# The down product's seven partial products in another order, with the row halves exchanged

## The chip, the cores and the metric

The kernel runs on one core of a Trainium2 chip, in one launch. The metric is the time on the device in microseconds, the median of several runs. Engines go by their names: TensorE (PE in the profile), VectorE (DVE), ScalarE (ACT), GpSimd (POOL) and the queue of SyncE (SP), which issues most transfers.

## The reference, cut to what matters

Two blocks follow each other on x of 1024 tokens by 1024 columns, all in float32. The change lies at the end of the first block, in the second product of its feed-forward layer, and what follows it is the norm that opens the second block:

```
x = x + merged @ w_o
h = rmsnorm(x, ln2_g)
x = x + (silu(h @ w_ffn_gate) * (h @ w_ffn_up)) @ w_ffn_down     # 2816 hidden columns
x = rmsnorm(x, final_g)
...
h = rmsnorm_2(x, norm1_w)
p = h @ w_in
```

## The kernel before

Every float32 product is made from three matmuls (the helper at lines 428 to 430): each operand is split into a high half, which ScalarE writes, and a low half, the difference, which VectorE writes, and the products high by high, high by low and low by high are summed.

The **down product** (function `feed_forward`) takes the activations, 1024 tokens by 2816, from DRAM and multiplies them by `w_ffn_down`, 2816 by 1024. It is done by a scheme of seven products in place of eight: tokens, hidden columns and output columns are each cut into two halves, and seven products of half-size sums and differences replace the eight quarter products. The products go by the numbers 1 to 7. Each has NK = 11 steps of 128 hidden columns, so that there are 77 steps, run in the order of the list `PRODUCTS`; `steps[e]` is the product and the block of step e. A step goes through five engines:

- SP loads the raw blocks (function `load`): for products 1 to 4 and 6 two pieces of 256 KB (128 by 512 floats each), for 5 and 7 three pieces, 1 MB in all. There are FF_RAW = 4 raw buffers, so the load of a step waits for both low halves of the step four before.
- VectorE makes the sums of a step (`down_sums`, lines 1639 to 1655): two for products 5, 6 and 7, one for 3 and 4, none for 1 and 2. Products 5 and 6 write them into a kept area, from which 6, 3 and 4 read.
- ScalarE writes the high halves of the two operands (`down_high`, lines 1549 and 1554) into one of FF_SLOTS = 7 slots, which is free when TensorE has done the step seven before.
- VectorE writes the two low halves (`down_low`, lines 1660 and 1662). In its program the sums of step e + 1 stand before the low halves of step e.
- TensorE does 12 matmuls of 128 by 128 by 512, three for each of the four token tiles of the half, into four PSUM banks (`down`). The products take the bank groups 0 to 3 and 4 to 7 in turn. Where a product is one of `OPENS` it starts its banks anew, else it goes on adding to what they hold.

When a product has ended, VectorE adds its four banks to the rows of x (`add`, line 1672) in one or two quarters, reading the bank and leaving it as it is. These **adds** stand in VectorE's program behind the low halves of the third step (f = 2) of the next product. TensorE waits, before it writes a bank for a product of position 2 or later, for the adds that read it (`s_add`, counted by `added_before`).

The last four steps are held back (HELD = 4): TensorE waits for the low halves of all 77 steps, then does the four steps tile by tile, and VectorE adds each tile as it comes.

The norms of the next stage begin in this one. For the first four of the eight token tiles, ScalarE measures the rows (lines 236 and 238), VectorE scales them (lines 279 and 281), ScalarE measures again and VectorE inverts (line 288). They stand between the steps of product 7, since the first half of the tokens is complete after the adds of product 3. Tiles 4 and 5 follow after the last adds, 6 and 7 in the next stage.

The order of all work is written out by hand, engine by engine, with semaphores.

Of the kernel before, what the change touches and what calls it, by code (L numbers as in the profile page):

```python
# [17 lines left out]
ALU = mybir.AluOpType  # L18
# [1292 lines left out]
def feed_forward(nc, A, x_tm, x_rows, hl, scr, first, s_add, tail, rows, done):  # L1311
# [13 lines left out]
    N = len(seq)  # L1325
    at = {qp: n for n, qp in enumerate(seq)}
    HT, NK, HELD = tiles // 2, NF // 2, 4
    PRODUCTS = (2, 1, 5, 6, 3, 7, 4)
    OPENS = (2, 1, 5, 4)
    NE = len(PRODUCTS) * NK  # L1330
    A_SUMS, B_SUMS = (5, 6, 3, 7), (5, 6, 7, 4)
    loads_of = {2: 2, 1: 2, 5: 3, 6: 2, 3: 2, 7: 3, 4: 2}
    steps = [(PRODUCTS[e // NK], e % NK) for e in range(NE)]
    loads_by = lambda e: 16 * sum(loads_of[steps[n][0]] for n in range(e % FF_RAW, e + 1, FF_RAW))
    sums_before = lambda e: sum((steps[n][0] in A_SUMS) + (steps[n][0] in B_SUMS) for n in range(e))
    added_before = [0, 4, 8, 12, 16]
    with ExitStack() as ctx:
        c = Core(nc, ctx)
        ring, stage, sums_t, T = first.ring, first.stage, first.sums, first.T
# [58 lines left out]
        @block.sync  # L1398
        def _(sp):
            def store(q):  # L1400
                sp.wait_ge(s_act, q + 1)
                if q == 0:
                    sp.wait_ge(s_even, 1)
                sp.dma_start(scr.act[q], act_f[q % 2][:]).then_inc(s_ast[q % 2], 16)

            def act_load(e, piece, f, r):
                if f >= NK or e < 2 * NK:
                    sp.wait_ge(s_ast[f % 2], 16 * (f // 2 + 1))
                sp.dma_start(act_raw[e % FF_RAW][:, piece], scr.act[f][:, r * HALF:(r + 1) * HALF]).then_inc(s_raw[e % FF_RAW], 16)

            def down_load(e, piece, f, h):
                sp.dma_start(down_raw[e % FF_RAW][:, piece], wd_v[:, f, h * HALF:(h + 1) * HALF]).then_inc(s_raw[e % FF_RAW], 16)

            def load(e):
                p, f = steps[e]
                b = e % FF_RAW
                if e >= FF_RAW:
                    sp.wait_ge(s_dlo, 2 * (e - FF_RAW) + 2)
                elif e == 1:
                    product_done(sp, at[NF - 1, 6])  # L1420
                elif e == 2:
                    product_done(sp, N - 1)
                if p == 2:
                    act_load(e, 0, f + NK, 0)
                    down_load(e, 0, f + NK, 0)
                elif p == 1:
                    act_load(e, 0, f, 0)
                    down_load(e, 0, f, 0)
                elif p == 5:
                    act_load(e, 0, f, 1)  # L1430
                    act_load(e, 1, f + NK, 1)
                    sp.dma_start(down_raw[b][:].rearrange("p h n -> p (h n)"), wd_v[:, f, :]).then_inc(s_raw[b], 16)
                elif p == 6:
                    act_load(e, 0, f, 0)
                    down_load(e, 0, f + NK, 1)
                elif p == 3:
                    act_load(e, 0, f + NK, 0)
                    down_load(e, 0, f + NK, 1)
                elif p == 7:
                    sp.dma_start(act_raw[b][:].rearrange("p r n -> p (r n)"), scr.act[f]).then_inc(s_raw[b], 16)  # L1440
                    down_load(e, 0, f + NK, 1)
                    down_load(e, 1, f, 1)
                else:
                    act_load(e, 0, f + NK, 1)
                    down_load(e, 0, f + NK, 0)

            for q in range(2, NF):
                if q > 2:
                    low_done(sp, at[q - 2, 4])
                    sp.wait_ge(s_sum, sums[q - 2, 3])  # L1450
                else:
                    sp.wait_ge(s_lo, PLAIN)
                for n in range(2):
                    sp.dma_start(stage[:, q % 2, n], first.w_v[n][:, :, q, :]).then_inc(loaded[q % 2], 16)
                if q >= 3:
                    store(q - 3)
            for q in range(NF - 3, NF - 1):
                store(q)
            load(0)
            load(1)  # L1460
            store(NF - 1)
            load(2)
            for e in range(3, NE):
                if e == 6:
                    norm_loads(sp)
                    sp.wait_ge(s_ast[0], 16 * (NF // 2))
                    sp.wait_ge(s_ast[1], 16 * (NF // 2))
                if 6 <= e < 6 + tiles:
                    t = e - 6
                    if t >= 2:  # L1470
                        sp.wait_ge(s_xr[t % 2], 16 * (t // 2))
                    sp.dma_start(x_tm[:, t], x_rows[t * P:(t + 1) * P, :]).then_inc(s_xr[t % 2], 16)
                load(e)
            sp.wait_ge(s_dlo, 2 * NE)
            for n in range(rows.NS):
                sp.dma_start(rows.stage[:, n], rows.w[0][:, n]).then_inc(rows.s_w[n], 16)
# [29 lines left out]
        def _(act):  # L1506
# [72 lines left out]
            silu(NF - 1, 1, s_c12, NF - 1)  # L1579
            for e in range(2, NE):  # L1580
                down_high(e)
                t = e - 5 * NK - 3
                if 0 <= t < HT:
                    measure_first(act, t)
                if 2 <= t < HT + 2:
                    measure(act, t - 2)
# [6 lines left out]
        def _(dve):  # L1593
            v = nc.vector
# [37 lines left out]
            def down_sums(e):  # L1632
                p, f = steps[e]
                b = e % FF_RAW
                a0, a1, b0, b1 = act_raw[b][:, 0], act_raw[b][:, 1], down_raw[b][:, 0], down_raw[b][:, 1]
                if p in A_SUMS:
                    dve.wait_ge(s_raw[b], loads_by(e))
                if p == 5:
                    v.tensor_tensor(act_sum[:, f], a0, a1, ALU.add).then_inc(s_dsum, 1)
                elif p == 6:  # L1640
                    v.tensor_tensor(act_sum[:, f], act_sum[:, f], a0, ALU.subtract).then_inc(s_dsum, 1)
                elif p == 3:
                    v.tensor_tensor(a0, a0, act_sum[:, f], ALU.subtract).then_inc(s_dsum, 1)
                elif p == 7:
                    v.tensor_tensor(a0, a0, a1, ALU.subtract).then_inc(s_dsum, 1)
                if p in B_SUMS:
                    dve.wait_ge(s_raw[b], loads_by(e))
                if p == 5:
                    v.tensor_tensor(down_sum[:, f], b1, b0, ALU.subtract).then_inc(s_dsum, 1)
                elif p == 6:  # L1650
                    v.tensor_tensor(down_sum[:, f], b0, down_sum[:, f], ALU.subtract).then_inc(s_dsum, 1)
                elif p == 7:
                    v.tensor_tensor(b0, b0, b1, ALU.subtract).then_inc(s_dsum, 1)
                elif p == 4:
                    v.tensor_tensor(b0, down_sum[:, f], b0, ALU.subtract).then_inc(s_dsum, 1)
# [8 lines left out]
            def add(j, i):  # L1664
                p = PRODUCTS[j]
                dve.wait_ge(s_d, (j + 1) * NK if j < 6 else NE - HELD + i + 1)
                if p in (2, 5):
                    t = i if p == 2 else HT + i
                    dve.wait_ge(s_xr[t % 2], 16 * (t // 2 + 1))
                for r, h in {2: [(0, 0)], 1: [(0, 0)], 5: [(1, 1)], 6: [(0, 1)], 3: [(0, 1)], 7: [(1, 0), (1, 1)], 4: [(1, 0)]}[p]:  # L1670
                    dst = x_tm[:, HT * r + i, h * HALF:(h + 1) * HALF]
                    v.tensor_tensor(dst, dst, banks[:, 4 * (j % 2) + i], ALU.subtract if p == 4 else ALU.add).then_inc(s_add, 1)

            dve.wait_ge(first.s_hi, 2)
            first.ahead_low(1)
# [23 lines left out]
            for e in range(2, NE):  # L1699
# [4 lines left out]
                if j and f == 2:  # L1704
                    for i in range(HT):
                        add(j - 1, i)
                t = e - 5 * NK - 4
                if 0 <= t < HT:
                    norm_x(dve, t)
                if 2 <= t < HT + 2:  # L1710
# [13 lines left out]
        def _(pe):  # L1724
# [45 lines left out]
            def down(e, i):  # L1770
                s, (p, f) = e % FF_SLOTS, steps[e]
                tok = slice(i * P, (i + 1) * P)
                return mm3(nc, banks[:, 4 * (e // NK % 2) + i], (first.act_hl[s][:, 0, tok], first.act_hl[s][:, 1, tok]),
                           (first.down_hl[s][:, 0], first.down_hl[s][:, 1]), p in OPENS and f == 0, f == NK - 1, further=True)

            freed = [None, None, (s_c21, NF - 2), (s_c12, NF - 2), (s_c11, NF - 2), (s_c11, NF - 1), (s_c21, NF - 1), (s_c12, NF - 1)]
            for e in range(NE - HELD):
                j, f = divmod(e, NK)
                pe.wait_ge(s_dlo, 2 * e + 2)
                for i in range(HT):  # L1780
                    if f == 0 and j < 2 and freed[4 * j + i]:
                        pe.wait_ge(*freed[4 * j + i])
                    elif f == 0 and j >= 2:
                        pe.wait_ge(s_add, added_before[j - 2] + i + 1)
                    last = down(e, i)
                last.then_inc(s_d, 1)
            pe.wait_ge(s_dlo, 2 * NE)
# [2395 lines left out]
def program(nc, A, out):  # L4183
    T, KT = A.x.shape[1] // P, A.x.shape[2] // P
    with ExitStack() as ctx:
# [18 lines left out]
        with ExitStack() as mixers:  # L4204
# [5 lines left out]
            with nc.sbuf_tensor("x_rows2", [P, T, KT * P], F32) as x_tm:  # L4210
                kept = hidden.loaded + [hidden.s_hi, hidden.s_lo, hidden.s_diff, hidden.s_gained]
                done = [s for s in USED if not any(s is k for k in kept)]
                with ExitStack() as second:
# [2 lines left out]
                    late.s_diff, late.small_at = c.sem("n3_differences"), nc.sbuf_base  # L4216
                    spot = lambda t: slice((t % 2 * T // 2 + t // 2) * P, (t % 2 * T // 2 + t // 2 + 1) * P)
                    parts = norm_parts(nc, c, "n3", x_tm, A.norm1_w_2[0], hl, x_out=scr.x4, row_gain=A.final_g,
                                       x_ready=lambda eng, t: eng.wait_ge(s_add, 17 + t if t < T // 2 else 29 + t - T // 2), late=late,
                                       put=lambda a, t: (hl[:, a, :, spot(t)], lambda ap: ap),  # L4220
                                       gained_free=lambda eng, t: eng.wait_ge(late.s_diff, 4 * (t // 2 + 1)))
                    late.s_stored, late.s_finished, late.s_gained, late.end = c.s_stored, c.s_finished, c.s_gained, nc.sbuf_base
# [41 lines left out]
```

## Time and profile before

| | us |
|---|---|
| median of 3 runs | 3307.98 |
| lowest and highest | 3306.47, 3314.58 |
| the profiled execution's own time | 3301.15 |
| its span, first to last instruction | 3298.8 |
| the down product in it, first to last matmul start | 1355.7 to 1576.9 |

Times in rows are microseconds from the start of the span unless marked ns. Matmuls are pipelined: a matmul's row is longer than the distance to the next row, and the distance of the starts is what it costs. A bracket at the end of a row of a timeline is the idle time ahead of it and the work that ended it. A row with x4 merges four instructions. "Granted clock" (PEclk) is the share of TensorE's full clock, 1.00 or 0.50 for 2.4 or 1.2 GHz.

### The profile page before, as it was taken

How to read it: one execution, taken by the hardware profiler on the slowest of the kernel's cores; microseconds unless marked ns; L12 is line 12 of the kernel's file. 1: busy time of each engine (PE TensorE's matmuls, PEld its weight loads, DVE VectorE, ACT ScalarE, POOL GpSimd, SP SyncE). 2: the span in 40 equal slices, each digit the busy share in tenths (PEclk: the TensorE clock that was granted, in tenths of full speed). 3: DMA queues.
4: the chain of work that ended last, by engine and by line, in shares of the span. 5: the costliest groups of instructions: out<-in, count | busy, mean ns of one | idle time of the engine just before them, and what ended most of it. 6: DMA issues, size and time to landing. Idle time of an engine off the chain costs nothing. (4 is left out here: it accounts for less than half of the span.)

```text
span 3298.8 us, 38615 instructions
## 1 busy us (share of the span) xinstructions
PE 3028.2 (92%) x13778; PEld 2480.0 (75%) x13778; DVE 2192.5 (66%) x2709; ACT 1618.9 (49%) x2341; POOL 680.6 (21%) x553
## 2 busy tenths in 40 slices
PE   6999999899989999999899999979878669999994
PEld 4777777687878888787688886767667558888883
DVE  6668677634354554589477775359566489999995
ACT  6554444411343333345444443345344258888883
POOL 4222222100132222000322220144132111111100
PEclk9999999999999999999899999989989879999997
DMA  3222222442322222577353343343253169999995
GB/s 91 71 84 78 85 85 83 160 128 83 128 74 86 77 90 83 201 268 238 112 121 102 103 113 111 110 185 115 77 168 115 61 249 394 393 385 379 380 373 225
DMA packets 386896, 533.37 MB, mean 162 GB/s; under 512 B 68240, under 2 KB 268944, under 8 KB 385712
## 3 DMA queue, kind: packets, MB, share of 16 engines
q1 hardware_dynamic: 368064, 480.80, 42.3%
q0 software_dynamic: 18672, 50.49, 4.1%
q8 instruction: 95, 1.56, 0.2%
q14 instruction: 65, 0.53, 0.0%
HBM read 458.71 MB, written 89.26 MB: 166 GB/s over the span
## 5 line engine op out<-in xcount | busy, mean ns | idle before, releaser
L3791 DVE TENSOR_TENSOR h_hl<-ex_stage,h_hl 128x1024 fp32r<-128x1024 f32 x256 | 304.5, 1219 | 37.7 <-ACT h_hl L3787 36.0
L3787 ACT ACTIVATE h_hl<-ex_stage 128x1024 fp32r<-128x1024 f32 x256 | 271.6, 1061 | 87.5 <-PE ex_ps_d L430 28.1
L428 PE MATMUL m_ps<-m_t,m_ring 128*128 128x512 f32 x432 | 173.5, 402 | 13.5 <-DVE m_sga L842 5.0
L430 PE MATMUL m_ps<-m_t,m_ring 128*128 128x512 f32 x432 | 170.0, 394 | 0.0
L429 PE MATMUL m_ps<-m_t,m_ring 128*128 128x512 f32 x432 | 169.8, 393 | 0.0
L3791 DVE TENSOR_TENSOR ex_w_hl<-ex_stage,ex_w_hl 128x1024 fp32r<-128x1024 f32 x128 | 155.1, 1233 | 5.4 <-ACT ex_w_hl L3787 5.3
L687 ACT ACTIVATE m_ring<-m_sums 128x512 fp32r<-128x512 f32 x108 | 67.7, 628 | 167.0 <-POOL m_sums L663 112.8
L3787 ACT ACTIVATE ex_w_hl<-ex_stage 128x1024 fp32r<-128x1024 f32 x128 | 134.9, 1055 | 23.6 <-DMA ex_stage<-in_exp_w_gate_dram 12.0
L1603 DVE TENSOR_TENSOR ff_ring<-ff_stage,ff_ring 128x512 fp32r<-128x512 f32 x63 | 60.5, 960 | 109.1 <-ACT ff_ring L1517 108.4
L428 PE MATMUL ff_ps<-ff_t_high,ff_ring 128*128 128x512 f32 x336 | 130.8, 389 | 0.9 <-DVE ff_up_odd L1622 0.9
L430 PE MATMUL ff_ps<-ff_t_high,ff_ring 128*128 128x512 f32 x336 | 130.7, 389 | 0.0
L429 PE MATMUL ff_ps<-ff_t_low,ff_ring 128*128 128x512 f32 x336 | 130.7, 389 | 0.0
L428 PE MATMUL ff_ps<-ff_down_hl,ff_act_hl 128*128 128x512 f32 x308 | 121.7, 395 | 7.6 <-DVE ff_down_hl L1662 7.6
L808 DVE TENSOR_TENSOR m_ring<-m_stage,m_ring 128x512 fp32r<-128x512 f32 x81 | 57.7, 712 | 96.7 <-ACT m_ring L687 96.4
L429 PE MATMUL ff_ps<-ff_down_hl,ff_act_hl 128*128 128x512 f32 x308 | 121.0, 393 | 0.0
L430 PE MATMUL ff_ps<-ff_down_hl,ff_act_hl 128*128 128x512 f32 x308 | 120.8, 392 | 0.0
L808 DVE TENSOR_TENSOR m_ring<-m_sums,m_ring 128x512 fp32r<-128x512 f32 x108 | 91.8, 851 | 41.8 <-ACT m_ring L687 39.9
L428 PE MATMUL ff_ps<-h_hl,ff_ring 128*128 128x512 f32 x284 | 111.3, 392 | 6.0 <-PEq L1138 6.0
L428 PE MATMUL m_ps<-h_hl,m_ring 128*128 128x512 f32 x248 | 102.5, 413 | 10.2 <-PEq L346 4.2
L429 PE MATMUL ff_ps<-h_hl,ff_ring 128*128 128x512 f32 x284 | 111.2, 392 | 0.0
L430 PE MATMUL ff_ps<-h_hl,ff_ring 128*128 128x512 f32 x284 | 111.0, 391 | 0.0
L428 PE MATMUL n_turned<-pc_t_high,pc_ring 128*128 128x512 f32 x272 | 106.5, 392 | 2.8 <-DVE pc_x L2353 2.8
(638 smaller groups left out, 9255.1 us busy)
## 6 DMA issues: line engine op xcount, KB each, us to landing
ex_stage<-in_exp_w_gate_dram SPq DMA_DIRECT2D x128, 512.0 KB, 5.3
ex_stage<-in_exp_w_up_dram SPq DMA_DIRECT2D x128, 512.0 KB, 5.3
ex_stage<-in_exp_w_down_dram SPq DMA_DIRECT2D x128, 512.0 KB, 5.3
m_stage<-in_w_in_dram SPq DMA_DIRECT2D x56, 512.0 KB, 4.8
ff_act_raw<-scratch_act SPq DMA_DIRECT2D x77, 256.0 KB, 3.3
ff_down_raw<-in_w_ffn_down_dram SPq DMA_DIRECT2D x77, 256.0 KB, 4.3
pc_stage<-in_w_in_dram SPq DMA_DIRECT2D x36, 512.0 KB, 5.3
ff_stage<-in_w_ffn_gate_dram SPq DMA_DIRECT2D x22, 512.0 KB, 3.8
```

What stands on the lines that cost most here:

```text
L428: nc.tensor.matmul(out, w_hl[0], x_hl[0], start=first, stop=False, skip_group_check=further)
L429: nc.tensor.matmul(out, w_hl[0], x_hl[1], start=False, stop=False, skip_group_check=further)
L430: return nc.tensor.matmul(out, w_hl[1], x_hl[0], start=False, stop=last, skip_group_check=further)
L687: nc.scalar.activation(ring[:, slot(n), 0], block_of[p](q), ACT.Copy).then_inc(s_hi, 1)
L808: v.tensor_tensor(ring[:, slot(n), 1], block_of[p](q), f32(ring[:, slot(n), 0]), ALU.subtract).then_inc(s_lo, 1)
L1603: v.tensor_tensor(ring[:, slot(n), 1], block_of[p](q), f32(ring[:, slot(n), 0]), ALU.subtract).then_inc(s_lo, 1)
L3787: nc.scalar.activation(w_hl[u][:, 0], stage[:, s], ACT.Copy).then_inc(s_hi, 1)
L3791: nc.vector.tensor_tensor(w_hl[u][:, 1], stage[:, slot(e, u)], f32(w_hl[u][:, 0]), ALU.subtract).then_inc(s_lo, 1)
```

## The change

The products run in the order 2, 1, 5, 6, 7, 4, 3 instead of 2, 1, 5, 6, 3, 7, 4. The bank groups are written out: products 2, 5 and 4 use banks 0 to 3 and 1, 6, 7 and 3 use banks 4 to 7; product 3 opens its banks anew instead of adding to those of 5. So product 5 is added to x by itself in two quarters, and 3 is added alone. The halves of the token rows change places: loads take the other half of the act blocks, the adds go to the other rows, and the x rows are loaded with tiles 4 to 7 first. Tiles 0 to 3 are now complete after the adds of product 4, and their norms stand between the steps of product 3, the last. There are 36 adds instead of 32. TensorE's first step of product 7 waits for the adds of product 6, which are in the banks that it goes on adding to.

```diff
-    PRODUCTS = (2, 1, 5, 6, 3, 7, 4)
-    OPENS = (2, 1, 5, 4)
+    PRODUCTS, GROUP = (2, 1, 5, 6, 7, 4, 3), (0, 1, 0, 1, 1, 0, 1)
+    OPENS = (2, 1, 5, 4, 3)
...
-    A_SUMS, B_SUMS = (5, 6, 3, 7), (5, 6, 7, 4)
+    A_SUMS, B_SUMS = (5, 6, 7, 3), (5, 6, 7, 4)
...
-    added_before = [0, 4, 8, 12, 16]
+    added_before = [(0, 1), (4, 1), (16, 1), (8, 2), (20, 2)]
...
                 elif p == 5:
-                    act_load(e, 0, f, 1)
-                    act_load(e, 1, f + NK, 1)
+                    act_load(e, 0, f, 0)
+                    act_load(e, 1, f + NK, 0)
...
-                    t = e - 6
-                    if t >= 2:
-                        sp.wait_ge(s_xr[t % 2], 16 * (t // 2))
+                    n, t = e - 6, (e - 6 + HT) % tiles
+                    if n >= 2:
+                        sp.wait_ge(s_xr[t % 2], 16 * (n // 2))
...
-                t = e - 5 * NK - 3
+                t = e - 6 * NK - 3
                 if 0 <= t < HT:
                     measure_first(act, t)
...
                 elif p == 7:
-                    v.tensor_tensor(a0, a0, a1, ALU.subtract).then_inc(s_dsum, 1)
+                    v.tensor_tensor(a0, a1, a0, ALU.subtract).then_inc(s_dsum, 1)
...
-                for r, h in {2: [(0, 0)], 1: [(0, 0)], 5: [(1, 1)], 6: [(0, 1)], 3: [(0, 1)], 7: [(1, 0), (1, 1)], 4: [(1, 0)]}[p]:
-                    dst = x_tm[:, HT * r + i, h * HALF:(h + 1) * HALF]
-                    v.tensor_tensor(dst, dst, banks[:, 4 * (j % 2) + i], ALU.subtract if p == 4 else ALU.add).then_inc(s_add, 1)
+                for r, h in {2: [(0, 0)], 1: [(0, 0)], 5: [(1, 1), (0, 1)], 6: [(0, 1)], 7: [(1, 0), (1, 1)], 4: [(1, 0)], 3: [(0, 1)]}[p]:
+                    dst = x_tm[:, HT * (1 - r) + i, h * HALF:(h + 1) * HALF]
+                    v.tensor_tensor(dst, dst, banks[:, 4 * GROUP[j] + i], ALU.subtract if p == 4 else ALU.add).then_inc(s_add, 1)
...
-                t = e - 5 * NK - 4
+                t = e - 6 * NK - 4
                 if 0 <= t < HT:
                     norm_x(dve, t)
...
                     elif f == 0 and j >= 2:
-                        pe.wait_ge(s_add, added_before[j - 2] + i + 1)
+                        pe.wait_ge(s_add, added_before[j - 2][0] + added_before[j - 2][1] * (i + 1))
...
-                                       x_ready=lambda eng, t: eng.wait_ge(s_add, 17 + t if t < T // 2 else 29 + t - T // 2), late=late,
+                                       x_ready=lambda eng, t: eng.wait_ge(s_add, 29 + t), late=late,
```

## Rows read from the trace of the kernel before

**Rows 1.** The page's head and its first part: busy time of each engine.

```profile
span 3298.8 us, 38615 instructions
...
PE 3028.2 (92%) x13778; PEld 2480.0 (75%) x13778; DVE 2192.5 (66%) x2709; ACT 1618.9 (49%) x2341; POOL 680.6 (21%) x553
```

**Rows 2.** Windows: stretch, length, PE, PEld, DVE, ACT, POOL busy, PEclk, DMA share, GB/s.

```profile
1453.00:1483.00 30.00, 30.00 (x134) 24.86 (x133) 28.30 (x47) 14.48 (x24) 0.00 (x0) 1.00 0.64 209
...
1513.00:1544.00 31.00, 30.14 (x131) 24.25 (x130) 30.65 (x54) 23.60 (x45) 0.00 (x0) 1.00 0.79 274
```

**Rows 3.** Waits, 1355 to 1577.5: who for whom, us in total, times, longest.

```profile
PE ff_ps L428 <- DVE ff_down_hl L1662: 7.6, 4, 4.4
...
ACT n_square L236 <- DVE x_rows L281: 5.7, 4, 2.7
```

**Rows 4.** Timeline of ScalarE in product 7: measurement, high halves, measurement.

```profile
1517.70 1.05 ACT L236 ACTIVATE n_square<-x_rows 128x1024 f32<-128x1024 f32 x1
...
1519.08 0.62 ACT L1549 ACTIVATE ff_act_hl<-ff_act_raw 128x512 fp32r<-128x512 f32 x1
...
1520.12 1.05 ACT L236 ACTIVATE n_square<-x_rows 128x1024 f32<-128x1024 f32 x1
```

**Rows 5.** Timeline of VectorE: adds of 5, first sum of 3, adds of 6.

```profile
1454.65 2.48 DVE L1672 TENSOR_TENSOR x_rows<-x_rows,ff_ps 128x512 f32<-128x512 f32 x4
1457.04 0.69 DVE L1641 TENSOR_TENSOR ff_kept_sums<-ff_kept_sums,ff_act_raw 128x512 f32<-128x512 f32 x1
...
1473.90 0.69 DVE L1643 TENSOR_TENSOR ff_act_raw<-ff_act_raw,ff_kept_sums 128x512 f32<-128x512 f32 x1
...
1483.08 2.48 DVE L1672 TENSOR_TENSOR x_rows<-x_rows,ff_ps 128x512 f32<-128x512 f32 x4 [1.02 <-PE ff_ps L430]
```

**Rows 6.** Timeline of TensorE: first matmuls of steps 44, 55, 66 and 73.

```profile
1482.88 0.39 PE L428 MATMUL ff_ps<-ff_down_hl,ff_act_hl 128*128 128x512 f32 x1
...
1512.80 0.39 PE L428 MATMUL ff_ps<-ff_down_hl,ff_act_hl 128*128 128x512 f32 x1
...
1544.23 0.39 PE L428 MATMUL ff_ps<-ff_down_hl,ff_act_hl 128*128 128x512 f32 x1
...
1566.12 0.50 PE L428 MATMUL ff_ps<-ff_down_hl,ff_act_hl 128*128 128x512 f32 x1 [1.81 <-DVE ff_down_hl L1662]
```

**Rows 7.** Timeline of VectorE: first sums of steps 29 and 55, adds of 3.

```profile
1433.97 0.69 DVE L1639 TENSOR_TENSOR ff_kept_sums<-ff_act_raw 128x512 f32<-128x512 f32 x1 [1.03 <-DMA ff_down_raw<-in_w_ffn_down_dram]
...
1501.67 0.69 DVE L1645 TENSOR_TENSOR ff_act_raw<-ff_act_raw 128x512 f32<-128x512 f32 x1 [1.80 <-DMA ff_down_raw<-in_w_ffn_down_dram]
...
1513.22 2.47 DVE L1672 TENSOR_TENSOR x_rows<-x_rows,ff_ps 128x512 f32<-128x512 f32 x4
```

**Rows 8.** Timeline of SP's queue: first issues for steps 29, 44 and 55.

```profile
1428.15 0.80 SPq L1409 DMA_DIRECT2D ff_act_raw<-scratch_act  x2
...
1469.19 0.34 SPq L1409 DMA_DIRECT2D ff_act_raw<-scratch_act  x1
...
1495.02 0.32 SPq L1440 DMA_DIRECT2D ff_act_raw<-scratch_act  x1
```

**Rows 9.** Timeline of TensorE after two idle times: first and last slow matmul.

```profile
931.20 0.77 PE L428 MATMUL ff_ps<-h_hl,ff_ring 128*128 128x512 f32 x1 [6.01 <-PEq L1138]
...
934.75 0.41 PE L430 MATMUL ff_ps<-h_hl,ff_ring 128*128 128x512 f32 x1
...
1365.72 0.80 PE L428 MATMUL ff_ps<-ff_down_hl,ff_act_hl 128*128 128x512 f32 x1 [4.37 <-DVE ff_down_hl L1662]
...
1371.79 0.39 PE L430 MATMUL ff_ps<-ff_down_hl,ff_act_hl 128*128 128x512 f32 x1
```

**Rows 10.** Timeline of VectorE: last low half of 65, adds of 7, last of 76.

```profile
1539.49 0.68 DVE L1662 TENSOR_TENSOR ff_down_hl<-ff_down_raw,ff_down_hl 128x512 fp32r<-128x512 f32 x1
...
1546.37 4.86 DVE L1672 TENSOR_TENSOR x_rows<-x_rows,ff_ps 128x512 f32<-128x512 f32 x8
...
1565.38 0.68 DVE L1662 TENSOR_TENSOR ff_down_hl<-ff_down_raw,ff_down_hl 128x512 fp32r<-128x512 f32 x1
```

More of the change, by code:

```diff
@@ L1423, in load @@
                 if p == 2:
-                    act_load(e, 0, f + NK, 0)
+                    act_load(e, 0, f + NK, 1)
                     down_load(e, 0, f + NK, 0)
                 elif p == 1:
-                    act_load(e, 0, f, 0)
+                    act_load(e, 0, f, 1)
                     down_load(e, 0, f, 0)
                 elif p == 5:
-                    act_load(e, 0, f, 1)
-                    act_load(e, 1, f + NK, 1)
+                    act_load(e, 0, f, 0)
+                    act_load(e, 1, f + NK, 0)
                     sp.dma_start(down_raw[b][:].rearrange("p h n -> p (h n)"), wd_v[:, f, :]).then_inc(s_raw[b], 16)
                 elif p == 6:
-                    act_load(e, 0, f, 0)
+                    act_load(e, 0, f, 1)
                     down_load(e, 0, f + NK, 1)
                 elif p == 3:
-                    act_load(e, 0, f + NK, 0)
+                    act_load(e, 0, f + NK, 1)
                     down_load(e, 0, f + NK, 1)
@@ L1443, in load @@
                 else:
-                    act_load(e, 0, f + NK, 1)
+                    act_load(e, 0, f + NK, 0)
                     down_load(e, 0, f + NK, 0)
@@ L1667, in add @@
                 if p in (2, 5):
-                    t = i if p == 2 else HT + i
-                    dve.wait_ge(s_xr[t % 2], 16 * (t // 2 + 1))
-                for r, h in {2: [(0, 0)], 1: [(0, 0)], 5: [(1, 1)], 6: [(0, 1)], 3: [(0, 1)], 7: [(1, 0), (1, 1)], 4: [(1, 0)]}[p]:
-                    dst = x_tm[:, HT * r + i, h * HALF:(h + 1) * HALF]
-                    v.tensor_tensor(dst, dst, banks[:, 4 * (j % 2) + i], ALU.subtract if p == 4 else ALU.add).then_inc(s_add, 1)
+                    dve.wait_ge(s_xr[i % 2], 16 * (i // 2 + 1 if p == 2 else (HT + i) // 2 + 1))
+                for r, h in {2: [(0, 0)], 1: [(0, 0)], 5: [(1, 1), (0, 1)], 6: [(0, 1)], 7: [(1, 0), (1, 1)], 4: [(1, 0)], 3: [(0, 1)]}[p]:
+                    dst = x_tm[:, HT * (1 - r) + i, h * HALF:(h + 1) * HALF]
+                    v.tensor_tensor(dst, dst, banks[:, 4 * GROUP[j] + i], ALU.subtract if p == 4 else ALU.add).then_inc(s_add, 1)
             dve.wait_ge(first.s_hi, 2)
@@ L1772, in down @@
                 tok = slice(i * P, (i + 1) * P)
-                return mm3(nc, banks[:, 4 * (e // NK % 2) + i], (first.act_hl[s][:, 0, tok], first.act_hl[s][:, 1, tok]),
+                return mm3(nc, banks[:, 4 * GROUP[e // NK] + i], (first.act_hl[s][:, 0, tok], first.act_hl[s][:, 1, tok]),
                            (first.down_hl[s][:, 0], first.down_hl[s][:, 1]), p in OPENS and f == 0, f == NK - 1, further=True)
```

## The prediction

> **What bounds the kernel now.** I read the page first: TensorE is busy 92% of the span [rows 1], so a change counts as far as it moves TensorE's next matmul. Then the stage of the down product, by windows: in the window that is mostly product 6, VectorE is busy 28.30 of 30.00 us, nearly as full as TensorE [rows 2]. Then the waits: inside the stage TensorE waited only for VectorE's low halves, 7.6 us in four waits [rows 3]. Last the timelines: a step (12 matmuls) takes TensorE 2.72 us, (1512.80 - 1482.88) / 11, and a matmul a twelfth of it, 0.227 [rows 6]. So TensorE sets the pace and VectorE runs a few steps ahead of it; what is to be seen is where that lead runs out.
>
> I number steps 0 to 76, eleven to a product. Four VectorE operations in a row take 1457.04 - 1454.65 = 2.39 us, and I use 0.60 us for each [rows 5]. VectorE's program gives a step its two low halves and one sum (products 3, 4) or two (5, 6, 7): 1.8 or 2.4 us. The adds of a finished product stand behind the low halves of the next product's third step.
>
> **Parts that cost nothing.** The exchanged row halves and the exchanged operands of product 7's act sum leave every count and size alone; act is loaded from the other half of the same blocks, and the x rows in another order on the same SP queue, at the same steps. Product 4 opens banks 0 to 3, whose reader (the adds of product 5) has ended a whole product before; product 3 opens banks 4 to 7 eight steps after product 7's adds were issued. Uncovered, either would cost one add, 0.7 us. All hidden.
>
> **Product 5 added in two places.** Four more adds, 4 x 0.60 = 2.4 us, at step 35, before the adds end. The low halves of step 36 are the third and fourth operation from 1457.04 on and so ended at 1459.5; now 1461.9. TensorE wanted step 36 eight steps before 1482.88, at 1461.1 [rows 5, 6], so it waits 0.8 us (1.0 with the slow first interval after a stop). This is swallowed by what comes next, because step 44 is set by VectorE alone. VectorE stays 2.4 us later, for product 6 ran without waits for data.
>
> **Product 7 straight after 6, on the same banks.** Before, product 3 stood between and the adds of 6 had 30 us. Now step 44 may not write bank 4 before VectorE has added it, and that add stands behind the low halves of step 46. The least price, if VectorE is already waiting there: the add began 1483.08 - 1482.88 = 0.20 us after TensorE could go on [rows 5, 6], lasts 0.68, and TensorE starts 0.06 after a release, 1566.12 less 1565.38 + 0.68 [rows 6, 10]: 0.94, with the slow first interval 1.05 us. The other three adds keep ahead of their banks (0.60 against 0.68 us of matmuls).
>
> But VectorE is not there. Its first sum of step 44 began at 1473.90 [rows 5]; with the four adds, 1476.3. To the adds it has four steps of four operations, 16 x 0.60 = 9.6 us, since 7 has two sums where 3 had one: 1485.9. And product 7 loads three pieces, 1 MB, for each step, where 3 loads half. A load may start only when the step four before it is split: for step 44 that was 1469.19, now 1471.6 [rows 8]. From such an issue to the sum that waited for it the trace shows 1433.97 - 1428.15 = 5.8 us after a lull and 1501.67 - 1495.02 = 6.65 us at the old start of 7 [rows 7, 8]. I take 6.2, between them, for the queue is emptier than at the second: 1477.8. From the first sum of 7 to the adds the old place took 1513.22 - 1501.67 = 11.55 us, with its waits for loads [rows 7]: 1489.35. The add and its release, 0.74: TensorE starts step 44 at 1490.1 instead of 1482.88, **+7.2 us**. Ends: no load is waited for, 1485.9 + 0.74, +3.8; the longer load, +7.7.
>
> The Trainium skill (DMA: Bandwidth & Descriptors, Anatomy of one DMA — SWDGE (gpsimd) path) gives about 2.0 us plus bytes over 436 GB/s for one DMA. By it 1 MB takes 4.4 us, an estimate from that page, and load 44 would be there at 1476.0, before VectorE asks: the +3.8 in place of the +7.2. The trace's 5.8 and 6.65 us for the three pieces speak against it [rows 7, 8].
>
> **The clock.** TensorE stands for some 6 us there. After an idle time of 4.37 us it ran at 1.2 GHz, 14 intervals in 1371.79 - 1365.72 = 6.07 us where 14 x 0.227 = 3.17 do: 2.9 lost. After 6.01 us idle, 8 intervals took 3.55 instead of 1.81: 1.7 lost [rows 9]. After 1.81 us [rows 6] it lost none. I take 2.3, between the two: **+2.3 us**; ends 0 and 2.9.
>
> **Products 7 and 4 afterwards.** VectorE, done with the adds at 1491.8, has split step 47 at 1494.2, where TensorE wants it at 1490.1 + 3 x 2.72 + 2.3 = 1500.6: a lead of 6.4 us. While its loads bind, a step of 7 takes (11.55 - 2.4) / 3 = 3.05 us, 0.33 more than TensorE's, so over the seven steps left the lead falls by 2.3 and holds. In product 4 VectorE waits for TensorE, adds eight (4.8 us, as at 1546.37 [rows 10]) and must have split step 58 within 0.2 + 4.8 + 1.8 = 6.8 us of TensorE's start of step 55, which needs it after 3 x 2.72 = 8.2. So this product runs at full pace, 29.9 us, where the sixth in order now takes 1544.23 - 1512.80 = 31.4 [rows 6], since the norms of the first four tiles lie in it: **-1.5 us**.
>
> **The norms, one product later.** They now lie in the last product, behind the adds of 4, and TensorE's last four steps wait for the low halves of step 76. Before, adds, norms and eight steps with two sums took 1540.17 (1539.49 and its 0.68) less 1513.22 = 26.95 us. Eight sums fall away: 22.15. TensorE thus starts step 73 at 0.20 + 22.15 + 0.06 = 22.4 us after step 66; it is 1566.12 - 1544.23 = 21.9 now, with eight adds and no norms [rows 6, 7, 10]. **+0.5 us**; up to +2.0 with two waits for loads, and no less than 0.4, as VectorE was busy 30.65 of 31.00 us in that window [rows 2]. The chain from the last matmul to the next stage is the same.
>
> **Sum:** 7.2 + 2.3 - 1.5 + 0.5 = +8.5 us. Against the profiled execution, span 3298.8 and own time 3301.15: 3307.3 and 3309.7. The median shown lies 6.8 above that execution: 3307.98 + 8.5 = **3316.5 us**. Own range +6 to +11.
>
> **Rivals.**
> A, short wait at full clock: loads come in time. For it: the DMA queues are only two thirds busy in product 6, as the window shows 0.64 [rows 2]. Against: both loads of 1 MB in [rows 7] were waited for. 3.8 - 1.5 + 0.5 = +2.8, 3310.8; with the clock lost, +4.5 to +5.7. Chance 0.13.
> This is the case that the rule of the Trainium skill named above would give.
> B, not slower: VectorE already stands at the adds of 6 when TensorE ends it, as it did before, with 1.02 us to spare [rows 5]. Then 1.05 - 1.5 + 0.5 = +0.05, and with the wait at step 36 +1.0. It decides at 1483.9: adds that begin by then make the change free. Against it stand 4.8 us of added operations alone. 3308 to 3309, chance 0.08.
> C, ScalarE becomes the bound of the last product: a measurement takes it 1519.08 - 1517.70 = 1.38 us and a pair of high halves 1520.12 - 1519.08 = 1.04 [rows 4]; eight and seven of them are 18.3 us, not far under VectorE's 22. Before, ScalarE waited 5.7 us in four waits for the normed rows [rows 3]; if half falls on VectorE, it adds 2.8 to the sum: +11.3, 3319.3. Against: VectorE was full in product 7, so it did not wait for ScalarE there [rows 2]. Chance 0.09.
> My own case has 0.70.
>
> **Numbers.** 0.3% is 9.9 us, about what a measurement of this kernel can tell. My own case comes to +9.6 with the longer load and the longer lost clock, and to +11.1 with loads waited for in the last product as well; 0.27 of its 0.70 lie above 9.9. With C slower has 0.36; faster only from B and A with the scatter of the runs (8 us between lowest and highest), 0.06; within, 0.58. Range 3308.5 to 3321.5: B's lower end is left out, A and C are in, with 2 us for scatter above C.
>
> **What would show it.** Adds of product 6 some 6 us after TensorE ends it; one idle time of TensorE of 5 to 7 us there, released by an add; 1.2 GHz behind it; a short wait at step 36; none in product 4; about 3.4 us at step 73; 36 adds. The prediction is wrong if the adds of 6 begin at once, if the loads of 7 land within 5 us, or if the waits in the last product come to over 6 us.

## The result: 0.2% slower, by a wait at the start of product 7 and the lower clock behind it

Twelve timed runs of each kernel on the same chips gave a median of 3315.06 us with the change (3310.3 to 3322.8) against 3307.5 without it (3303.9 to 3314.6). The ratio is 1.0020, interval 1.0011 to 1.0029, which is +6.6 us with an interval of +3.6 to +9.6; the medians themselves lie 7.6 us apart. The forecast was +8.5 and 3316.5 us.

The page of the changed kernel, its head and its first part, against [rows 1]:

```profile
span 3314.9 us, 38619 instructions
...
PE 3035.2 (92%) x13778; PEld 2485.7 (75%) x13778; DVE 2200.9 (66%) x2713; ACT 1618.5 (49%) x2341; POOL 681.4 (21%) x553
```

This execution's own time is 3316.73 us, against 3301.15. Its span is 16.1 us longer than that of the execution before, more than twice what the runs show, so the first thing is to cut off what doesn't belong to the change. TensorE's timeline of the stage does that, first matmuls of steps 0, 36, 44, 55, 66 and 73, with the last one ahead of step 44 and the last of the stage:

```profile
1354.34 0.39 PE L428 MATMUL ff_ps<-ff_down_hl,ff_act_hl 128*128 128x512 f32 x1
...
1461.72 0.50 PE L428 MATMUL ff_ps<-ff_down_hl,ff_act_hl 128*128 128x512 f32 x1 [1.32 <-DVE ff_down_hl L1662]
...
1483.42 0.39 PE L430 MATMUL ff_ps<-ff_down_hl,ff_act_hl 128*128 128x512 f32 x1
1488.63 0.77 PE L428 MATMUL ff_ps<-ff_down_hl,ff_act_hl 128*128 128x512 f32 x1 [4.82 <-DVE x_rows L1671]
...
1520.96 0.39 PE L428 MATMUL ff_ps<-ff_down_hl,ff_act_hl 128*128 128x512 f32 x1
...
1550.88 0.39 PE L428 MATMUL ff_ps<-ff_down_hl,ff_act_hl 128*128 128x512 f32 x1
...
1573.28 0.50 PE L428 MATMUL ff_ps<-ff_down_hl,ff_act_hl 128*128 128x512 f32 x1 [3.20 <-DVE ff_down_hl L1662]
...
1584.11 0.39 PE L430 MATMUL ff_ps<-ff_down_hl,ff_act_hl 128*128 128x512 f32 x1
```

From its first matmul to its last the stage takes 1584.11 - 1354.34 = 229.77 us; before, it took 221.19. So the stage itself costs **+8.6 us**. It began 1.4 us earlier here, and the other 9 us come behind it, where both kernels run the same instructions. The timed runs of one and the same kernel spread over 11 to 12.5 us. From the last matmul of the stage to the end of the span the profiled executions of all the kernels below take between 1721.7 and 1733.2 us; with the products in the old order it was 1721.9 us before and 1731.5 with product 5 in two places. So those 9 us are no more than this part varies by itself, and are not a price of the new order. From here on I give distances from the first matmul of step 0, which keeps what lies ahead of the stage out of every comparison.

| | step 44 | 44 to 55 | 55 to 66 | 66 to 73 | 73 to last | sum |
|---|---|---|---|---|---|---|
| before [rows 6] | 127.14 | 29.92 | 31.43 | 21.89 | 10.81 | 221.19 |
| changed | 134.29 | 32.33 | 29.92 | 22.40 | 10.83 | 229.77 |
| difference | +7.15 | +2.41 | -1.51 | +0.51 | +0.02 | +8.58 |
| forecast | +7.2 | +2.3 | -1.5 | +0.5 | 0 | +8.5 |

0.5 us of the +7.15 is older than the changed part: step 33 already began at 97.74 against 97.22. VectorE also reached the adds of 5 later, by 1.1 us; what that means for the +7.15 is said in the part on the prediction.

The windows of the changed kernel: most of product 6; the start of product 7; all of 7; product 4; product 3, the last. The columns are those of [rows 2].

```profile
1452.10:1482.00 29.90, 28.58 (x126) 23.33 (x125) 29.03 (x48) 12.35 (x20) 0.00 (x0) 1.00 0.64 221
...
1488.60:1493.80 5.20, 5.17 (x13) 4.09 (x14) 5.20 (x9) 1.72 (x3) 0.00 (x0) 0.53 0.85 302
1488.60:1521.00 32.40, 32.37 (x133) 26.57 (x134) 26.30 (x43) 14.31 (x23) 0.00 (x0) 0.92 0.85 291
1521.00:1550.90 29.90, 29.90 (x134) 24.75 (x133) 25.12 (x41) 12.55 (x21) 0.00 (x0) 1.00 0.59 186
1550.90:1584.50 33.60, 30.39 (x133) 24.49 (x131) 25.43 (x44) 22.97 (x46) 0.00 (x0) 1.00 0.30 101
```

The reader is to see two things. In the first window VectorE has almost no time left, 29.03 of 29.90 us are busy, where it had a little more before [rows 2]. And TensorE is full in product 7 (32.37 of 32.40), yet the window is 2.5 us too long: the granted clock was 0.53 for its first 5.2 us, the 1.2 GHz level.

TensorE's waits from 1350 to 1580, for [rows 3]:

```profile
PE ff_ps L428 <- DVE ff_down_hl L1662: 9.6, 3, 5.1
PE ff_ps L428 <- DVE x_rows L1671: 4.8, 1, 4.8
```

The second row is new: TensorE now waits for an add of a finished product, which it never did in [rows 3]. VectorE's timeline around that place, to be laid beside [rows 5]:

```profile
1454.39 4.87 DVE L1671 TENSOR_TENSOR x_rows<-x_rows,ff_ps 128x512 f32<-128x512 f32 x8
1459.17 0.69 DVE L1641 TENSOR_TENSOR ff_kept_sums<-ff_kept_sums,ff_act_raw 128x512 f32<-128x512 f32 x1
...
1476.71 0.69 DVE L1645 TENSOR_TENSOR ff_act_raw<-ff_act_raw 128x512 f32<-128x512 f32 x1 [0.46 <-DMA ff_down_raw<-in_w_ffn_down_dram]
...
1479.57 0.69 DVE L1645 TENSOR_TENSOR ff_act_raw<-ff_act_raw 128x512 f32<-128x512 f32 x1 [0.37 <-DMA ff_down_raw<-in_w_ffn_down_dram]
...
1485.39 0.69 DVE L1645 TENSOR_TENSOR ff_act_raw<-ff_act_raw 128x512 f32<-128x512 f32 x1 [0.77 <-DMA ff_down_raw<-in_w_ffn_down_dram]
...
1487.80 2.48 DVE L1671 TENSOR_TENSOR x_rows<-x_rows,ff_ps 128x512 f32<-128x512 f32 x4
...
1521.16 4.87 DVE L1671 TENSOR_TENSOR x_rows<-x_rows,ff_ps 128x512 f32<-128x512 f32 x8 [3.48 <-PE ff_ps L430]
```

Eight adds in a row stand where four stood. The adds of product 6 begin at 1487.80 with nothing in brackets: VectorE didn't wait for TensorE there, it came late. Before, the same adds had waited 1.02 us for TensorE [rows 5]. At 1521.16, one product on, VectorE is ahead again and waits 3.48 us for TensorE. SP's queue issued the first load of step 44 at 1471.32 ([rows 8] has 1469.19):

```profile
1471.32 0.32 SPq L1440 DMA_DIRECT2D ff_act_raw<-scratch_act  x1
```

### The profile page after: what moved, and what is told of

Same layout as the page of the kernel before. It is cut to its first block and busy times, and to the rows that moved or that the text cites. A ratio compares the mean times of both kernels' runs of the same rounds, so it can differ in the third digit from the quotient of the medians.

```text
span 3314.9 us, 38619 instructions
## 1 busy us (share of the span) xinstructions
PE 3035.2 (92%) x13778; PEld 2485.7 (75%) x13778; DVE 2200.9 (66%) x2713; ACT 1618.5 (49%) x2341; POOL 681.4 (21%) x553
## 5 line engine op out<-in xcount | busy, mean ns | idle before, releaser
L428 PE MATMUL ex_ps_g<-ex_w_hl,ex_x_hl 128*128 128x512 f32 x256 | 104.9, 410 | 4.9 <-DVE ex_x_hl L3828 4.9
```

Source lines behind the costliest of these rows:

```text
L428: nc.tensor.matmul(out, w_hl[0], x_hl[0], start=first, stop=False, skip_group_check=further)
```

## The experiments

The theory: VectorE comes to the adds of product 6 late, by its own operations (four more adds ahead, and 16 operations, 9.6 us, from the first sum of 7 on) and by the loads of product 7, and the idle time this leaves in TensorE costs it the clock on top. Rivals were that the loads alone set the time, that the clock's price is not real or is paid elsewhere, and that the repeated adds of 5 or the norms carry the loss. "Time" in each heading is the ratio to the kernel before on the same chip, with its interval.

**Second adds of 5 behind the low halves of step 48, two steps after the adds of 6. Time 1.0012 (1.0001 to 1.0024).** On the changed kernel, the second half of the adds of 5 is taken out of the full stretch:

```diff
-added_before = [(0, 1), (4, 1), (16, 1), (8, 2), (20, 2)]
+added_before = [(0, 1), (4, 1), (12, 1), (16, 1), (20, 2)]
...
-for r, h in {... 5: [(1, 1), (0, 1)], ...}[p]:
+for r, h in {... 5: [(0, 1)] if again else [(1, 1)], ...}[p]:
...
+if j == 4 and f == 4:
+    for i in range(HT):
+        add(2, i, True)
```

> The changed kernel, with the second four of product 5's eight adds moved from step 35 to step 48, behind the adds of 6. I measure from the first matmul of step 0 in the profile; in the changed kernel step 44 starts at 134.3 us and step 55 at 166.6. My theory (VectorE comes late to the adds of 6 by the work in front of them): no wait at step 36, adds of 6 2.4 us earlier, step 44 at 131.9, step 55 at 164.2, the idle time at step 44 hardly shorter (about 4 us), since TensorE also gets there 1.5 us earlier. So 2.4 us less than the changed kernel. Rival (the hand-over of the banks costs what it costs, whatever stands before it): step 44 at 132.8, only the 1.5 us of step 36 saved.

```profile
1485.21 0.76 PE L428 MATMUL ff_ps<-ff_down_hl,ff_act_hl 128*128 128x512 f32 x1 [4.63 <-DVE x_rows L1671]
```

Step 44 began at 1485.21 - 1353.09 = 132.12 (expected 131.9) and step 55 at 163.55 (164.2). Taking 2.4 us of VectorE's work out of its way gave back 2.2. The rival's 132.8 is only 0.7 us away, so the surer reading is VectorE's own: from the adds of 5 to the adds of 6 it took 131.29 - 100.25 = 31.04 us, where the changed kernel took 133.46 - 100.05 = 33.41, 2.4 less. VectorE's own operations count in full there, and the loads alone don't set the time. Behind 4.63 us idle, steps 44 to 54 took 31.43 us, so the clock cost about 1.5 here and 2.4 in the changed kernel.

**Adds of 6 one place or two places earlier. Times 1.0015 (1.0003 to 1.0028) for two, 1.0011 (0.9999 to 1.0022) for one.** On the changed kernel:

```diff
-if j and f == 2:
+if j and f == (0 if j == 4 else 2):     # two places earlier
+if j and f == (1 if j == 4 else 2):     # in the other kernel: one
```

> The changed kernel, with the adds of product 6 behind the low halves of step 44 instead of step 46. Theory: VectorE stands there in time, the adds start 0.2 us after TensorE ends product 6, step 44 starts at 130.2 us (134.3 in the changed kernel), 1.05 us after it could, and the clock stays at 2.4 GHz. But VectorE's lead is gone: a wait of 1.3 us at step 45, and then it is bound by its loads at 3.05 us a step, some 2 us more of short waits. Step 55 at 161.7 to 163.7 against 166.6: 3 to 5 us less. Rival (a hand-over to VectorE and back costs several us by itself): step 44 no earlier than 133.

> The changed kernel, with the adds of product 6 behind the low halves of step 45, between the place of the changed kernel (46) and that of the experiment with 44. Theory: step 44 starts at 131.0 us from the first matmul of step 0, its idle time 1.8 us, no wait at step 45 and no clock lost at 44; then VectorE is bound by its loads and TensorE waits 1 us in small pieces. Step 55 at 162 us (166.6 in the changed kernel, 162.3 with the adds behind step 44). Rival (what is not waited for at 44 always comes back as waits in product 7): step 55 at 164 or later.

TensorE and VectorE, adds two places earlier:

```profile
1484.38 0.47 PE L428 MATMUL ff_ps<-ff_down_hl,ff_act_hl 128*128 128x512 f32 x1 [0.87 <-DVE x_rows L1671]
...
1488.49 0.50 PE L428 MATMUL ff_ps<-ff_down_hl,ff_act_hl 128*128 128x512 f32 x1 [1.12 <-DVE ff_down_hl L1662]
```

```profile
1483.55 2.48 DVE L1671 TENSOR_TENSOR x_rows<-x_rows,ff_ps 128x512 f32<-128x512 f32 x4 [0.38 <-PE ff_ps L430]
```

TensorE, adds one place earlier:

```profile
1487.25 0.47 PE L428 MATMUL ff_ps<-ff_down_hl,ff_act_hl 128*128 128x512 f32 x1 [0.87 <-DVE x_rows L1671]
```

With two places, step 44 began at 130.23 (expected 130.2) and 55 at 162.28 (161.7 to 163.7). The 0.87 us idle is the least price that an add and its release have on this spot: VectorE itself had been waiting for TensorE, 0.38 us. The adds in front then make VectorE late with the low halves of the next steps, as at 1488.49: steps 44 to 54 took 32.05 us instead of 29.92, 2.1 us in small waits, about what the clock had cost. The 4.1 us gained at step 44 stay, 4.3 at step 55. With one place, 55 came at 162.15 (expected 162) and 44 at 132.11 instead of 131.0, since the wait at step 36 was 2.2 us in this execution (a gap of 2.42 between two starts) and TensorE ran at 1.2 GHz behind it; the idle time at 44 was 0.87 instead of the expected 1.8. Both kept the clock at step 44.

**Both at once: second adds of 5 later, adds of 6 one place earlier. Time 1.0002 (0.9993 to 1.0011).**

The adds of 6 stand behind the low halves of step 45, the second four adds of 5 behind those of step 50.

> As the one before, and the second four adds of product 5 moved from step 35 to step 50. Theory (after a short hand-over VectorE and its loads, at about 3 us a step, are the bound of product 7, so that work moved into it is paid there): step 44 at 129 us, but step 55 at 162 to 163, no earlier than without the move. Rival (the two savings add up): step 55 at 159.7.

```profile
1482.87 0.47 PE L428 MATMUL ff_ps<-ff_down_hl,ff_act_hl 128*128 128x512 f32 x1 [1.64 <-DVE x_rows L1671]
...
1513.20 0.39 PE L428 MATMUL ff_ps<-ff_down_hl,ff_act_hl 128*128 128x512 f32 x1
```

My own expectation fell here. I had 129 and 162 to 163, for I held that behind the adds VectorE and its loads would keep product 7 at about 3 us a step. It ran from 127.90 to 158.23, 30.33 us against 29.92 at full pace, with the four adds of step 50 inside it. The rival, that the two savings add up (159.7), was right. The step came 1.5 us earlier still; VectorE had reached the adds of 5 at 99.26, 0.8 earlier than in the changed kernel. So the loads did not hold product 7 here. In this form the new order is not to be told from the old by its time.

**Adds of 6 two places later. One execution, 3325.28 us.** The same line with 4 instead of 2 for the product after 6.

> The changed kernel, with the adds of 6 behind the low halves of step 48 instead of 46: the suspected wait made longer by two steps of VectorE. Theory: adds at 138.3 to 139.6 us instead of 133.5, step 44 at 139.0 to 140.3, one for one, and the last matmul 4.8 to 6.1 us later than in the changed kernel. Rival (what TensorE waits for is something else, such as the low halves): step 44 stays at 134.3.

```profile
1496.06 0.77 PE L428 MATMUL ff_ps<-ff_down_hl,ff_act_hl 128*128 128x512 f32 x1 [11.34 <-DVE x_rows L1671]
```

The adds began at 1495.24 - 1355.91 = 139.33 (expected 138.3 to 139.6) and step 44 at 140.15 (139.0 to 140.3). So the place of the adds in VectorE's row sets the start of step 44 in both directions, 3 us a step outwards (139.33 - 133.46 = 5.87 for two) and somewhat less inwards, where TensorE's own end stops it. The last matmul moved by +9.0 us against the changed kernel, where I expected 4.8 to 6.1: 2.8 of it is the clock behind step 73, told of below.

**Product 7 with half its loads. Time 1.0019 (1.0010 to 1.0028).** It leaves out one half of what product 7 loads, and the sums take what already lies in the other half of the buffers, so the output is not the reference's.

```diff
-loads_of = {2: 2, 1: 2, 5: 3, 6: 2, 3: 2, 7: 3, 4: 2}
+loads_of = {2: 2, 1: 2, 5: 3, 6: 2, 3: 2, 7: 2, 4: 2}
...
-sp.dma_start(act_raw[b][:].rearrange("p r n -> p (r n)"), scr.act[f]).then_inc(s_raw[b], 16)
+act_load(e, 0, f, 1)
...
-down_load(e, 1, f, 1)
```

> The changed kernel with product 7 loading 512 KB for a step instead of 1 MB: one half of the act block and one of the two down blocks are left out, and the sums are made with what lies in the buffers, all operations as before. Theory (VectorE is late mostly by its own operations, the loads add a part): no waits for loads from the first sum of 7 to the adds of 6, 9.6 us between them instead of 11.1, step 44 about 2 us earlier than in the changed kernel, at 132.3 us from the first matmul of step 0, still with an idle time of 3 us. Rival (the loads of 1 MB are what makes VectorE late): step 44 within 1.5 us of the time at which it could start, 129.3. Rival (the loads do not matter): 134.3, as in the changed kernel.

```profile
1487.47 0.47 PE L428 MATMUL ff_ps<-ff_down_hl,ff_act_hl 128*128 128x512 f32 x1 [2.72 <-DVE x_rows L1670]
```

From the first sum of 7 to the adds VectorE took 9.64 us, 16 operations by 0.60, as expected (9.6), and not 11.09. Step 44 began at 131.66, 2.6 us earlier. So the loads were 1.5 us of the delay between sum and adds and about 1 ahead of it. The clock was lost all the same, behind only 2.72 us idle, (44 to 55 took 31.63 us), and the timed runs are no better than with the full loads. I leave that open: the interval is 6 us wide, so the 3.4 us that the stage gained can hide in it.

**The idle time filled with 20 more matmuls. Time 1.0024 (1.0015 to 1.0034).** On the changed kernel, ahead of step 44 into bank 0, with data that lies ready; what they write is overwritten later:

```diff
+if e == 4 * NK:
+    pe.wait_ge(s_add, 16)
+    for _ in range(20):
+        nc.tensor.matmul(banks[:, 0], first.act_hl[e % FF_SLOTS][:, 0, 0:P],
+                         first.down_hl[e % FF_SLOTS][:, 0],
+                         start=True, stop=True, skip_group_check=True)
```

> The changed kernel, with 20 more matmuls of 128 x 128 x 512 in front of step 44's first, on bank 0, which is free then and is opened anew by product 4; they change no result and last 4.5 us at the full rate, within the idle time. Theory: step 44 starts where it did (134.3 us), but the clock stays at 2.4 GHz and steps 44 to 54 take 29.9 us instead of 32.3; the last matmul 2.4 us earlier than in the changed kernel. Rival (the slow matmuls after the wait are not from the idle time): 32.3 us again.

TensorE's timeline and a window behind the filling:

```profile
1487.79 4.70 PE L1782 MATMUL ff_ps<-ff_down_hl,ff_act_hl 128*128 128x512 f32 x20
1492.96 0.50 PE L428 MATMUL ff_ps<-ff_down_hl,ff_act_hl 128*128 128x512 f32 x1 [0.48 <-DVE x_rows L1671]
...
1523.05 0.39 PE L428 MATMUL ff_ps<-ff_down_hl,ff_act_hl 128*128 128x512 f32 x1
```

```profile
1493.00:1499.00 6.00, 6.00 (x26) 4.95 (x27) 6.00 (x11) 2.47 (x4) 0.00 (x0) 1.00 0.84 306
```

The clock stayed at 1.00, and 44 to 55 took 1523.05 - 1492.96 = 30.09 us (expected 29.9) against 32.33 with the idle time. So the 2.3 us of the forecast are the clock's price: without the idle time it isn't paid. But the kernel is no faster: step 44 began at 137.01, 2.7 us later than without the filling. The reason lies ahead of the filling, in code that both share, and it is VectorE's: it reached the adds of 5 at 101.03 (100.05 in the changed kernel) and the first sum of step 44 at 125.19 (122.37):

```profile
1481.14 0.69 DVE L1645 TENSOR_TENSOR ff_act_raw<-ff_act_raw 128x512 f32<-128x512 f32 x1 [1.73 <-DMA ff_down_raw<-in_w_ffn_down_dram]
```

The load was waited for 1.73 us instead of 0.46. The filling itself ends 0.5 us before the add comes and delays nothing in this execution. Its timed runs show no gain either, so that the clock's price is real is shown by the trace alone.

**Product 5 in two places, alone, in the old order. Time 1.0005 (0.9995 to 1.0015).** On the kernel before, with product 3 opening its banks anew as in the change:

```diff
-added_before = [0, 4, 8, 12, 16]
+added_before = [(0, 1), (4, 1), (8, 2), (16, 1), (20, 1)]
...
-for r, h in {... 5: [(1, 1)], ...}[p]:
+for r, h in {... 5: [(1, 1), (0, 1)], ...}[p]:
```

> The kernel before, in its own order 2, 1, 5, 6, 3, 7, 4, with one part of the change alone: product 5 is added in two places and product 3 opens its banks anew. Theory: a wait at step 36 of 0.9 to 1.5 us, no other; step 44 at 128.1 to 128.7 (127.1 in the kernel before), the adds of 6 on time, and the last matmul 0.5 to 1.5 us later than in the kernel before. Rival (the four more adds are what costs): 4 us or more.

```profile
1461.81 0.50 PE L428 MATMUL ff_ps<-ff_down_hl,ff_act_hl 128*128 128x512 f32 x1 [1.19 <-DVE ff_down_hl L1662]
...
1483.70 0.39 PE L428 MATMUL ff_ps<-ff_down_hl,ff_act_hl 128*128 128x512 f32 x1
...
1567.73 0.50 PE L428 MATMUL ff_ps<-ff_down_hl,ff_act_hl 128*128 128x512 f32 x1 [2.21 <-DVE ff_down_hl L1662]
```

Step 44 began at 128.60 (expected 128.1 to 128.7), +1.5, and did not wait. So up to step 44 the short wait at step 36 is all that the second place costs by itself, and 7 behind 6 is needed for the rest of the +7.15. The last matmul came 3.9 us later, where I expected 0.5 to 1.5: 73 to last took 12.42 instead of 10.81, the clock once more, and the stretches from 55 to 73 were 0.8 longer.

**The norms one product later, alone. Time 1.0003 (0.9991 to 1.0014).** On the kernel before:

```diff
-t = e - 5 * NK - 3     # ScalarE
+t = e - 6 * NK - 3
...
-t = e - 5 * NK - 4     # VectorE
+t = e - 6 * NK - 4
```

> The kernel before, with the norms of the first four tiles between the steps of the last product instead of the sixth. Theory: the sixth product at full pace, 29.9 us for its 11 steps (31.4 before), and the distance from the start of step 66 to that of step 73 is 0.2 + 22.15 + 2.4 + 0.06 = 24.8 us (21.9 before), since the eight adds of 7 are in it too; the last matmul 1.4 us later than before. Rival (ScalarE becomes the bound in the last product): 27 us or more from step 66 to 73.

```profile
1545.76 0.39 PE L428 MATMUL ff_ps<-ff_down_hl,ff_act_hl 128*128 128x512 f32 x1
...
1571.55 0.80 PE L428 MATMUL ff_ps<-ff_down_hl,ff_act_hl 128*128 128x512 f32 x1 [6.59 <-DVE ff_down_hl L1662]
```

55 to 66 took 29.92 us (expected 29.9), so the -1.5 is real and is the norms. 66 to 73 took 25.79 where 24.8 was expected, since the adds began 1.2 us behind step 66's start and not 0.2. All of the gain comes back in the last product, and more.

**The adds of 7 behind everything, in the old order. Time 0.9981 (0.9972 to 0.9990), median 3304.46 us.** The last product's step 73 had waited for low halves that stood behind eight adds nobody was waiting for. On the kernel before:

```diff
-if j and f == 2:
+if j and f == 2 and j < 6:
...
+for i in range(HT):
+    add(5, i)
...
+dve.wait_ge(s_add, 28)
```

> The kernel before, with the eight adds of product 7 moved from step 68 to behind the low halves of step 76, where VectorE stood idle for 8 us in the last four steps. Theory: no wait at step 69 (0.7 us) and none at 73 (2.0 us); from the start of step 66 to that of step 73 19.1 to 19.3 us instead of 21.9, last matmul 2.7 us earlier. The add of the first held tile comes at most 1.5 us late and the later ones on time. Total 2 to 3 us less than before (ratio 0.9992). Rival (the late adds push the measurement of tile 4 and with it the next stage): nothing gained.

TensorE's first matmuls of steps 66 and 73, and VectorE's adds:

```profile
1542.47 0.39 PE L428 MATMUL ff_ps<-ff_down_hl,ff_act_hl 128*128 128x512 f32 x1
...
1561.51 0.39 PE L428 MATMUL ff_ps<-ff_down_hl,ff_act_hl 128*128 128x512 f32 x1
```

```profile
1560.96 5.59 DVE L1672 TENSOR_TENSOR x_rows<-x_rows,ff_ps 128x512 f32<-128x512 f32 x9
1567.15 0.69 DVE L1672 TENSOR_TENSOR x_rows<-x_rows,ff_ps 128x512 f32<-128x512 f32 x1 [0.61 <-PE ff_ps L430]
```

66 to 73 took 19.04 us (expected 19.1 to 19.3), seven steps at full pace, without the wait of [rows 6]; the eight adds and the first of the last product run in one piece while TensorE works on its last steps. The last matmul came at 217.14, 4.05 us earlier than before. 1.2 of that lie ahead of step 33, and the other 2.8 are the expected 2.7. This kernel beats both. Its timed gain, 6.3 us with an interval of 3.3 to 9.3, is larger than the 2 to 3 us that I expected; the profiled stage shows no more than these 2.8, and the rest is not explained.

The whole set, the stage in the profiled execution beside the timed ratio in us of 3307.5:

| kernel | last matmul | timed |
|---|---|---|
| adds of 7 last | 217.14 | -6.3 |
| before | 221.19 | 0 |
| 5 later, adds of 6 one earlier | 222.95 | +0.7 |
| 5 twice alone | 225.05 | +1.7 |
| half the loads | 226.39 | +6.3 |
| norms later alone | 226.85 | +1.0 |
| adds of 6 two earlier | 227.13 | +5.0 |
| adds of 6 one earlier | 228.12 | +3.6 |
| second adds of 5 later | 228.31 | +4.0 |
| changed | 229.77 | +6.6 |
| filled | 230.25 | +7.9 |

The order is roughly kept. Taken from the kernel before, the two columns differ by up to 5 us (norms later alone: +5.7 in the stage, +1.0 timed). The half width of the intervals is 3 to 4 us, and one profiled execution varies too: VectorE reached the adds of 5 between 97.94 and 100.98 us in four kernels whose code is the same up to there (before, adds of 7 last, 5 twice alone, norms later alone). The kernel that ran only once is left out.

## Why the prediction was right, step by step

**Step 44, +7.2: right, +7.15.** The chain was the one described. The sum of step 44 began 1476.71 - 1471.32 = 5.39 us behind the issue of its load, where I took 6.2. From that sum to the adds it was 1487.80 - 1476.71 = 11.09 us, where I took 11.55. Both were less than forecast, 1.3 us together. What made up for it was no term of mine: VectorE reached the adds of 5 at 100.05 us, 1.1 later than the 98.91 that I had started from, so the load was issued at 116.98 and not at 115.9. Executions of the same code scatter by 3 us at this place, so that the forecast is met within 0.1 us is luck; with VectorE where it was before, step 44 would have come at about 133.2, +6.0 (an estimate). By the formula of the Trainium skill (DMA: Bandwidth & Descriptors, Anatomy of one DMA — SWDGE (gpsimd) path) I had estimated 4.4 us for this 1 MB. The measured 5.39, for three loads on SP's queue, is 1 us above it, and the measurement decides.

**The wait at step 36, 0.8 to 1.0: too small, 1.5.** The gap of two starts was 1.71 us, less 0.227. VectorE reached the adds of 5 about 1.1 us later, counted from step 0, than before (1454.39 - 1354.34 = 100.05 against 98.91), TensorE came only 0.5 later, and the second four cost 2.4 on top as forecast. That step 44 swallows it held: its start is VectorE's. Where step 44 doesn't wait, as in the experiment with 5 twice alone, it costs 1.5.

**"Adds of 6 some 6 us after TensorE ends it": 4.2.** TensorE's last matmul ahead of step 44 began at 1483.42, so it could go on from about 1483.6, and the adds began at 1487.80. TensorE itself had come later by the wait at 36, so the idle time was shorter than forecast while the start of step 44 was right. The idle time, 4.82 us, lay just under the 5 to 7 that I had named.

**The clock, +2.3: right, +2.41,** shown by the filled kernel (30.09 against 32.33). The 2.3 was a choice between two rows, 1.7 and 2.9, and the last part shows how far such a term scatters.

**Products 7 and 4, -1.5: right, -1.51,** shown by the norms moved alone (29.92). No wait in product 4, as forecast, and VectorE 3.48 us ahead at its adds.

**The norms in the last product, +0.5: right, +0.51,** the wait at step 73 was 3.20 us idle (forecast about 3.4). By itself, with product 7's eight adds in the last product, the same move made 66 to 73 3.9 us longer than before: the 2.9 expected there, and 1.0 because the adds began 1.2 us behind step 66's start and not 0.2. The new order has four adds there instead of eight, 2.4 us less, and that leaves 0.5. ScalarE did not become the bound (rival C): the stretch took the 22.4 us that VectorE's operations make. Rival A (short wait at full clock) and rival B (VectorE in time) fell with the rows at 1487.80 and 1488.63. L1671 stands 36 times in the changed kernel, as forecast.

What stays open: why half the loads gave a stage 3.4 us shorter and no gain in time, why the adds of 7 behind everything gained more than their stage, and why the part behind the stage takes 1721.7 to 1733.2 us from one execution to the next.

## What to carry to other kernels

Where two engines are both about full, put a finished buffer's reader and its next writer as far apart as the order allows: here 30 us of distance hid a hand-over that costs 7 us, and the lost clock besides, when the distance is nothing. Count the second engine's own operations between "where it stands now" and "where it is next waited for"; that count alone, 16 by 0.60 us, gave +3.8 of the forecast +7.2, and the waits for the loads the rest. Putting the adds ahead of such work, and moving adds that nobody waits for behind it, brought the new order back to +0.7 us. And look for work that nobody waits for standing ahead of work that somebody does: moving eight adds behind the last low halves gave the only kernel here that is faster than the one before.

## What the hardware showed that was not expected

The same idle time cost the clock in some executions and not in others. Ahead of step 73 TensorE stood idle for 3.2 us in eight kernels. From there to the last matmul it took 10.83 us in the changed kernel, 10.78 with half the loads and 10.83 filled, at full clock; and 12.43, 12.21, 12.39, 13.61 and 13.64 in the others (second adds of 5 later, adds of 6 two earlier, both at once, adds of 6 two later, adds of 6 one earlier), partly at 1.2 GHz. That is 0 to 2.8 us for one and the same wait. A wait of 2.2 us lost 1.6 us (5 twice alone), one of 1.81 before lost none [rows 6]. At step 36, 2.03 us cost the clock (adds of 6 one earlier) and 2.58 did not (adds of 6 two earlier). So a term for the clock behind an idle time of 2 to 3.2 us should be carried as a range from 0 to 2.8 us, not as a value. It may also be a part of the scatter between runs that no change of the code explains; the runs do not show how large a part.
